# Picks kept in DRAM in gather order, a second search over 80 pairs, and fronts every 38 slots

## The diff under test

The sixteen sorted values of each half make 256 pairs. Now only 80 cells are formed, in four bands of (first row, rows, columns): the best 16 must lie in them. The place of a pick in a band is turned into row and column by comparisons. For tiles 1 to 5 the expert numbers and gates go to DRAM and are read back in the order in which the v rows are combined (nine loads a tile, from 128-byte runs), in place of regrouping copies on VectorE; the u gathers follow that order. Buffers hold two tiles of picks rather than five. A front takes 20 slots of stages and 18 of chunks, and the dense ticks are spread over slots 307 to 752.

```diff
+BANDS = ((0, 2, 16), (2, 2, 8), (4, 4, 4), (8, 8, 2))
+CELLS = sum(rows * width for _, rows, width in BANDS)
-STAGE_SLOTS = 24
-CHUNK_SLOTS = 32
+STAGE_SLOTS = 20
+CHUNK_SLOTS = 18
...
+        def ordered(t, n):
+            return n if t == 0 else n % SIDE * QUAD + n // SIDE
...
+                def store_picks(f):
+                    sp.wait_ge(idx_ready, f + 2)
+                    sp.dma_start(idx_dram[f], idx_out[:, :]).then_inc(picks_stored, 16)
+                    sp.wait_ge(gates_ready, f + 2)
+                    sp.dma_start(gates_dram[f], gexp[:, :, :].rearrange("p h k -> p (h k)")).then_inc(picks_stored, 16)
+
+                def load_picks(t):
+                    sp.wait_ge(picks_stored, 32 * t)
+                    if t >= 2:
+                        sp.wait_ge(v_used, PICKS // SIDE * (t - 1))
+                    sp.dma_start(idx[:, t % 2, :], idx_dram[t]).then_inc(picks_loaded, 16)
+                    for r in range(SIDE):
+                        rows, cols = slice(r * QUAD, (r + 1) * QUAD), slice(r * QUAD, (r + 1) * QUAD)
+                        sp.dma_start(idx_v[rows, t % 2, :].rearrange("p (c b) -> p c b", c=SIDE),
+                                     idx_dram[t][:, cols].rearrange("(c p) b -> p c b", c=SIDE)).then_inc(picks_loaded, 16)
+                        sp.dma_start(gates_v[rows, t % 2, :].rearrange("p (c b) -> p c b", c=SIDE),
+                                     gates_dram[t][:, cols].rearrange("(c p) b -> p c b", c=SIDE)).then_inc(picks_loaded, 16)
...
+                    f = (slot - FIRST_LATE) // SPAN
+                    if 1 <= f < GATHERED and slot == begins(f + 1):
+                        store_picks(f)
+                        if f == 1:
+                            load_picks(1)
+                    if t >= 0 and n == LAG + 4 and t + 2 < GATHERED:
+                        load_picks(t + 2)
...
                     def cell(g):
-                        return slice(g * TOPK * TOPK, (g + 1) * TOPK * TOPK)
+                        return slice(g * CELLS, (g + 1) * CELLS)
...
-                        link(dve.tensor_tensor(sums.rearrange("p (h i j) -> p h i j", i=TOPK, j=TOPK),
...
+                        for first, count, width in BANDS:
+                            band = cells[:, :, done:done + count * width].rearrange("p h (i j) -> p h i j", j=width)
+                            last = dve.tensor_tensor(
+                                band, v4[:, 0, h0:h1, first:first + count].unsqueeze(3).to_broadcast([P, G, count, width]),
+                                v4[:, 1, h0:h1, 0:width].unsqueeze(2).to_broadcast([P, G, count, width]), ALU.add)
...
-                        dve.tensor_scalar(bhalf[:, 0, picks], flat, 4, None, ALU.logical_shift_right)
-                        dve.tensor_scalar(bhalf[:, 1, picks], flat, 15, None, ALU.bitwise_and)
+                        for w, mask in enumerate((8, 4, 2, 1)):
+                            dve.tensor_scalar(bits_u[:, w, :], flat, mask, None, ALU.bitwise_and)
...
+                        dve.tensor_tensor(vals[:, h0:h1, 1:TOPK], vidx_f[:, h0:h1, 1:TOPK],
+                                          vidx_f[:, h0:h1, 0:TOPK - 1], ALU.subtract)
+                        link(dve.tensor_copy(bits, bits_u), 17 + pos)
+                        for w, (first, _, _) in enumerate(BANDS[1:]):
+                            bound = float(sum(rows * width for at, rows, width in BANDS if at < first))
+                            last = dve.scalar_tensor_tensor(bits[:, w, :], bhalf_f[:, 0, picks], bound, bits[:, w, :],
+                                                            ALU.is_lt, ALU.mult)
+                        link(dve.tensor_reduce(bhalf_f[:, 1, picks], bits.rearrange("p w n -> p n w"), AX, ALU.add),
+                             19 + pos)
...
-                        regroup(idx_v[:, kept_at, picks], idx[:, kept_at, picks]).then_inc(idx_v_ready, 1)
+                        if f == 0:
+                            dve.wait_ge(idx_ready, turn)
+                            regroup(idx_v[:, 0, picks], idx[:, 0, picks]).then_inc(idx_v_ready, 1)
...
-                        if f < GATHERED:
-                            regroup(gates_v[:, kept_at, picks], gexp[:, :, :].rearrange("p h k -> p (h k)")[:, picks]
+                        if f == 0:
+                            regroup(gates_v[:, 0, picks], gexp[:, :, :].rearrange("p h k -> p (h k)")[:, picks]
                                     ).then_inc(gates_ready, 1)
+                        elif f < GATHERED:
+                            dve.sem_inc(gates_ready, 1)
```

More of the change, by code:

```diff
@@ L45 @@
 MIX_STEPS = 3
-FRONT_STEPS = 25
-FIRST_STEPS = 19
+FRONT_STEPS = 28
+FIRST_STEPS = 22
+BANDS = ((0, 2, 16), (2, 2, 8), (4, 4, 4), (8, 8, 2))
+CELLS = sum(rows * width for _, rows, width in BANDS)
 FIRST_HEADS = 3
@@ L57 @@
 DT = DENSE * P
-KEPT = 5
+LOADS = 9
 HALF_KEYS = NKEYS // 2
@@ L1072, in retrieval_constants @@
     return dict(pwq=sb("pwq", [P, KC, D], F32), keys=sb("keys", [P, NKEYS], F32), ident=sb("ident3", [P, P], F32),
-                iota=sb("iota3", [P, NKEYS], F32), ln=sb("ln_rows3", [P, 4, D], F32), h1=sb("h1_tile", [P, D], F32),
+                iota=sb("iota3", [P, NKEYS + TOPK], F32), ln=sb("ln_rows3", [P, 4, D], F32), h1=sb("h1_tile", [P, D], F32),
                 consts_loaded=sem("consts3_loaded"), pwq_loaded=sem("pwq_loaded"), h1_loaded=sem("h1_loaded"))
@@ L1162, in _, with attend_and_retrieve @@
                     act.activation(destination(g), groups[g % 4][:, :], ACT.Copy).then_inc(group_copied, 1)
-def attend_and_retrieve(nc, h1_dram, h2_dram, peer_u, peer_uT, peer_v, out, tables, kept):
+def attend_and_retrieve(nc, h1_dram, h2_dram, idx_dram, gates_dram, peer_u, peer_uT, peer_v, out, tables, kept):
     with ExitStack() as ctx:
@@ L1174, in attend_and_retrieve @@
         iota16 = iota[:, 0:TOPK]
+        row_first = iota[:, NKEYS:NKEYS + TOPK]
         eps = sb("eps3", [P, 1], F32)
@@ L1188, in attend_and_retrieve @@
         comb = sb("comb", [P, QUAD], F32)
-        idx_v = sb("idx_v", [P, KEPT, PICKS], mybir.dt.int32)
-        gates_v = sb("gates_v", [P, KEPT, PICKS], F32)
-        idx = sb("idx", [P, KEPT, PICKS], mybir.dt.int32)
+        idx_v = sb("idx_v", [P, 2, PICKS], mybir.dt.int32)
+        gates_v = sb("gates_v", [P, 2, PICKS], F32)
+        idx = sb("idx", [P, 2, PICKS], mybir.dt.int32)
+        idx_out = sb("idx_out", [P, PICKS], mybir.dt.int32)
+        dense_picks = sb("dense_picks", [P, DENSE, 3, PICKS], F32)
         act_u = sb("act_u", [P, 2, TOPK], F32)
@@ L1238, in attend_and_retrieve @@
         h2_stored, h2_loaded = sem("h2_stored"), sem("h2_loaded")
+        picks_stored, picks_loaded = sem("picks_stored"), sem("picks_loaded")
         dense_loaded, dense_turned, dense_ready = sem("dense_h2_loaded"), sem("dense_turned"), sem("dense_ready")
@@ L1403, in gather_u @@
                     elif n == 0:
-                        pool.wait_ge(idx_ready, t + 2)
+                        pool.wait_ge(picks_loaded, 16 * LOADS * t)
+                    at = ordered(t, n)
                     if g >= U_RING:
@@ L1407, in gather_u @@
                     pool.indirect_dma_start(out=u_ring[:, g % U_RING, :], out_offset=None, in_=peer_u,
-                                            in_offset=bass.IndirectOffsetOnAxis(ap=idx[:, t % KEPT, n:n + 1], axis=0)
+                                            in_offset=bass.IndirectOffsetOnAxis(ap=idx[:, t % 2, at:at + 1], axis=0)
                                             ).then_inc(u_landed[g % U_RING], 16)
@@ L1414, in gather_v @@
                         pool.wait_ge(idx_v_ready, 1 if n == 0 else 2)
-                    elif n == 0:
-                        pool.wait_ge(idx_v_ready, t + 2)
+                    at = ordered(t, n)
                     if g >= V_RING:
@@ L1419, in gather_v @@
                     pool.indirect_dma_start(out=v_ring[:, g % V_RING, :], out_offset=None, in_=peer_v,
-                                            in_offset=bass.IndirectOffsetOnAxis(ap=idx_v[:, t % KEPT, n:n + 1], axis=0)
+                                            in_offset=bass.IndirectOffsetOnAxis(ap=idx_v[:, t % 2, at:at + 1], axis=0)
                                             ).then_inc(v_landed[g % V_RING], 16)
@@ L1529, in turn_dense @@
                     pe.wait_ge(picks_ready, DENSE)
-                    for w, kind in enumerate((idx_v, gates_v, idx)):
+                    for w in range(3):
                         for e in range(DENSE):
                             at = D + w * DT + e * P
-                            last = pe.transpose(wide[:, at:at + P], kind[:, (GATHERED + e) % KEPT, :].bitcast(F32),
-                                                ident[:, :])
+                            last = pe.transpose(wide[:, at:at + P], dense_picks[:, e, w, :], ident[:, :])
                     last.then_inc(picks_turned, 1)
@@ L1780, in weigh @@
                     dve.wait_ge(gelu_done, PHEADS * t + h + 1)
```

(87 more changed lines are left out.)

## What the kernel has to compute

```python
s_top, i_top = lax.top_k(scores, 16)               # 8 heads, two halves of 128 keys
cand = s_top[..., 0, :, None] + s_top[..., 1, None, :]   # 16 x 16 sums
best, c_idx = lax.top_k(cand.reshape(..., 256), 16)
i1 = take_along_axis(i_top[..., 0, :], c_idx // 16)
i2 = take_along_axis(i_top[..., 1, :], c_idx % 16)
expert = i1 * 128 + i2
gates = softmax(best)
act = einsum('bthkd,btd->bthk', u[expert], x)
out = einsum('bthk,bthkd->btd', gates * gelu(act), v[expert])
```

## Where the time went without the edit

| | before |
|---|---|
| median of 3 runs | 4158.03 us (4157.88 to 4165.16) |
| profiled execution | 4169.69 us, span 4167.9 us |
| busy PE / DVE / POOL | 3166.7 / 2198.2 / 1906.9 us |
| DMA moved by gathers | 805.40 MB, 52.1% of 16 engines' span |
| DMA moved by other queues | 268.36 MB, 17.0% |

### Profiler output for the unedited kernel

How to read it: one execution, slowest core, us unless ns; L and a number is a source line. 1 busy time by engine, 2 the same in 40 slices (tenths; PEclk the granted TensorE clock), 3 DMA queues, 4 the chain that set the end, 5 groups by cost and what they waited for, 6 DMA issues and landing times.

```text
span 4167.9 us, 39428 instructions
## 1 busy us (share of the span) xinstructions
PE 3166.7 (76%) x13938; PEld 1984.0 (48%) x13938; DVE 2198.2 (53%) x4634; ACT 839.8 (20%) x2473; POOL 1906.9 (46%) x1592
## 2 busy tenths in 40 slices
PE   8999969898795173645545463649999999999994
PEld 5778856566373030313122130328655558655551
DVE  2340057667203848585777768588334338333334
ACT  1320023232111121221212121212111112111111
POOL 1342200000000757676777777673655553555655
PEclk8999979999897586867777686856999996999997
DMA  2322241211140978898888989995999995999998
GB/s 83 121 91 98 79 174 59 72 45 59 65 189 6 335 275 315 308 332 312 319 313 318 347 308 325 335 333 167 393 409 409 410 409 198 367 409 410 409 409 308
DMA packets 313627, 1075.96 MB, mean 258 GB/s; under 512 B 33248, under 2 KB 56672, under 8 KB 311792
## 3 DMA queue, kind: packets, MB, share of 16 engines
q0 software_dynamic: 221184, 805.40, 52.1%
q1 hardware_dynamic: 92272, 268.36, 17.0%
HBM read 1037.46 MB, written 36.18 MB: 258 GB/s over the span
## 4 chain that ended last, share of the span: by engine, by line
PE 29%; DMA 11%; DVE 11%; POOL 9%; issue 6%; another core or an unknown queue 2%; ACT 1%; POOLq 0%; ACTq 0%; DVEq 0%
DMA u_ring<-in_u_dram,idx 6%; PE small L1561 6%; PE wide L1573 6%; PE acc L1451 6%; DMA v_ring<-in_v_dram,idx_v 5%; POOL v_ring L1419 5%; POOL u_ring L1407 5%; PE small L1549 4%; PE wide L1490 3%; DVE u_ring L1773 3%; PE small L1505 2%; PE wide L1476 2%; PE small L1458 1%; DVE work L1974 1%
## 5 line engine op out<-in xcount | busy, mean ns | idle before, releaser
L1407 POOL DMA_INDIRECT u_ring<-in_u_dram,idx x768 | 856.5, 1115 | 1267.5 <-DVE idx L1979 798.0
L1773 DVE CUSTOM_DVE_ANT_0 u_ring<-u_ring,h 128x1024 f32<-128x1024 f32 x768 | 933.4, 1223 | 742.5 <-DMA u_ring<-in_u_dram,idx 656.5
L1419 POOL DMA_INDIRECT v_ring<-in_v_dram,idx_v x768 | 900.5, 1173 | 570.4 <-PE acc L1451 340.4
L1451 PE MATMUL acc<-v_ring,spread_w 128*32 128x512 f32 x3072 | 525.7, 813 | 681.6 <-DMA v_ring<-in_v_dram,idx_v 609.9
L1451 PEld LDWEIGHTS acc<-v_ring,spread_w 128*32 128x32 f32 x3072 | 105.2, 133 | 1030.3 <-issue 910.1
L1561 PE MATMUL small<-pwq 128*128 128x256 f32 x2048 | 471.8, 384 | 1.6 <-ACT memory_tables L1698 1.6
L1573 PE MATMUL wide<-pwq,memory_tables 128*128 128x512 f32 x1024 | 463.4, 596 | 0.0
L1561 PEld LDWEIGHTS small<-pwq 128*128 128x128 f32 x2048 | 389.7, 192 | 123.0 <-issue 75.1
L1573 PEld LDWEIGHTS wide<-pwq,memory_tables 128*128 128x128 f32 x1024 | 191.7, 190 | 218.3 <-issue 213.6
L1641 ACT ACTIVATE spread_w<-comb,w_v 128x32 f32<-128x32 f32 x768 | 194.1, 311 | 268.0 <-PE acc L1451 125.2
L692 PE MATMUL mix_bank<-w_out,mixT 128*128 128x512 f32 x512 | 226.3, 598 | 2.4 <-ACT mixT L882 2.4
(11 more groups left out here) (286 smaller groups left out, 4130.6 us busy)
## 6 DMA issues: line engine op xcount, KB each, us to landing
pwq<-in_uT_dram SPq DMA_DIRECT2D x128, 512.0 KB
pwq<-in_v_dram SPq DMA_DIRECT2D x128, 512.0 KB
w_nat<-in_w_nat_dram SPq DMA_DIRECT2D x6, 2048.0 KB, 8.7
nat_dram<-stage SPq DMA_DIRECT2D x48, 256.0 KB, 2.2
u_ring<-in_u_dram,idx POOLq DMA_INDIRECT x768
v_ring<-in_v_dram,idx_v POOLq DMA_INDIRECT x768
scanT_dram<-stage SPq DMA_DIRECT2D x22, 512.0 KB, 2.9
w_tr<-in_w_tr_dram SPq DMA_DIRECT2D x18, 512.0 KB, 4.0
```

The lines of the kernel that those rows point to most:

```text
L1407: pool.indirect_dma_start(out=u_ring[:, g % U_RING, :], out_offset=None, in_=peer_u, in_offset=bass.IndirectOffsetOnAxis(ap=idx[:, t % KEP ...
L1419: pool.indirect_dma_start(out=v_ring[:, g % V_RING, :], out_offset=None, in_=peer_v, in_offset=bass.IndirectOffsetOnAxis(ap=idx_v[:, t % K ...
L1451: last = pe.matmul(acc[c * QUAD:(c + 1) * QUAD, half * 512:(half + 1) * 512], spread_w[:, slot, :], v_ring[:, slot, half * 512:(half + 1) ...
L1773: dve.tensor_tensor_reduce(out=row, in0=row, in1=h2[:, s, :], scale=1.0, scalar=0.0, op0=ALU.mult, op1=ALU.add, accum_out=act_u[:, (n // T ...
```

## Forecast, written ahead of the run

Slot pace in the fronts and full DMA engines at 409 GB/s behind them bound the kernel; 323 us paid, less 238 saved in seven fronts, less 30 given back, is 55 us longer: 4210 us, between 4130 and 4275.

## On the chip

New time over old: 1.0062, so slower.

The changed kernel takes 4190.66 us (median of 14 runs, 4178.3 to 4208.87) beside 4166.75 us for the kernel before on the same chip. The medians differ by 24 us; taken over all runs the ratio is 1.0062, 95% interval 1.0041 to 1.0083, some 26 us more. The profiled execution took 4198.34 us, its span is 4196.5 us.

The account below looks back on a forecast made before the run.

Parts of the forecast that it names:

- Behind the fronts a slot costs its bytes: Dense stretch: each of 126 slots moved there costs 1.05 MB at 409 GB/s, 2.56 us, in all 323 us.
- the two short stretches: Where one-hot products are built: bound by VectorE, they now carry seven more slots each, giving back some 30 us.
- A front is a chain and then a search: Each late front: stage chain 80 us for 20 slots, then search mostly on VectorE 73 us; 153 us in all.
- What the old front cost: Seven later fronts before the change: 56 slots at 3.35 us each, 187 us a front, 1313 us in all.
- The VectorE work saved: Search of each front: 80 cells save 7 us, regrouping copies 7, sums 1; small operations add about 3 us.
- The detour through memory costs little: Small loads of picks from DRAM come a tile ahead of use and cost little; no size given.
- The way to the other side: Fronts: stage chain shrinks with its gathers and combines; front 138 us, seven save 343, kernel 4108 us; faster 0.22.

## Afterwards

### Why the prediction was right on the side and twice too high

The forecast was 4210 us, 52 us more than the median then known; measured were 4190.66 us and, by the ratio to the kernel before, 0.62%, about 26 us more.

**The main cause.** A slot, that is a gather of u and one of v, was cheaper inside a front (attention, norm, key scores and the two top-16 searches of one tile) than it is behind the fronts, in the dense stretch, where all of u and v also stream through TensorE. The change moved 126 slots from the one to the other. Between the changed kernel and one with its new search but the old places (24 and 32 slots a front, dense products from slot 433), the seven fronts differ by 1321.3 - 1085.0 = 236 us, 1.9 us a slot, and the dense stretch by 1585.3 - 1285.0 = 300 us, 2.4 us a slot. These traces are from two chips; with the changed kernel's fronts as they ran on the other chip, 1071.6 us, it is 250 us and 2.0 us a slot, still less than 2.4. By the ratios that kernel stands at 0.9972 of the kernel before and the changed one at 1.0062, so the places cost 0.9%, some 37 us, and the rest of the change gives about 0.3% back. The new places alone, with the old search, took 4226.54 us, ratio 1.0199.

**Behind the fronts a slot costs its bytes: right.** Predicted were 126 x 2.56 = 323 us, less some 30 us that the two short stretches in which the one-hot masks are built give back; 302 us were measured, 9 more than that. At 409 GB/s the dense stretch's bytes, by my count, need 1146 us before and 1469 after, and it took 137 and 116 us more than that: 21 us came back. With half of each v block unloaded, 33.5 MB less, the stretch fell by 70 us, though no engine had less to do. That rate stands in this window of the changed kernel (PE, PEld, DVE, ACT, POOL busy, clock, DMA share, GB/s):

```profile
2700.00:2900.00 200.00, 169.52 (x698) 94.63 (x701) 81.68 (x145) 37.16 (x149) 130.46 (x118) 0.94 1.03 409
```

The Trainium skill, Perfetto Trace Analysis, section Roofline, says that a core running alone can pull more than its 358 GB/s share of the memory, bounded by its 16 DMA engines at about 435 GB/s. The trace agrees, with 409.

**A front is a chain and then a search: right, and its length with some luck.** I gave the stages 80 us for 20 slots and the search 73, in all 153; measured were 1085.0 / 7 = 155. Cut at the first search instruction, the two are 86.8 and 66.6 us: the stages were 7 us too low and the search 6 us too high, and the two errors cancel. The chain was 87.9 us before, at 24 slots (90.1, and 86.9 after, from its first ScalarE copy): taking four slots from it bought one to three us where I had ten, because its length is made of products, copies and norms in series, and VectorE is busy for only 34 of 90 us in it. Nearly all that a front lost came from the search, 100.6 us before. With half of the cross-attention's products left out the chain fell to 75.2 us, the search stayed, and the fronts lost 80.5 us in all. With four stage slots put back the chain grew by 4.9 us, 1.2 a slot, while the dense stretch lost 2.9 a slot.

**What the old front cost: five microseconds too low.** I took 187 us from the slot rate of one window; the seven took 1342.9 us, 192 each, in the trace of the kernel before. So 258 us were saved where I had 238: 20 us of the 26 by which the sum, 55 us, lies above the 28.6 us between the two traces. A term that I left out, the first front's shorter search, lets the slots start 11 us sooner, and the end is 5 us shorter; the dense stretch, 9 us dearer, goes against them. Such a term of 20 us is about what chips differ by, so its size holds for these two traces only.

**The VectorE work saved: right in size, wrong in what it buys.** I counted 12 us a front; VectorE's busy time in a front fell by 10 us, with the old places and with the new ones. But with the old places the late fronts did not get shorter by an amount that the runs can tell: the whole kernel gained 8 us at the median, no more than the first front's 12. With the new places they fell by 5 to 7 us each. With the old places the gathers hold the front, at 3.35 us a slot: VectorE waits 142 us for landing rows there, and even with half of the cross-attention's products left out the old front got at most 4.2 us shorter, against 11.5 for the new one. With the new places the search is VectorE's, and its 6 us are saved; but the regrouping copies came after the expert numbers, whose write already starts the next chain 0.3 us later, so their 7 us lay beside the chain, which took 85.1 us with them and 84.9 without. I had taken all 12 as time of the front.

**The detour through memory costs little: right.** The kernel with it at the old places is 0.3% faster than the kernel before, and POOL's idle time in the changed kernel between 1450 and 2520 us, 440 us, is spent on ring buffers (306 us) and on its own issuing (133 us) but for about one microsecond, so hardly any on picks. The detour was not run without the new search.

**The way to the other side.** I gave the fronts 138 us if the chain shrank with the gathers between its steps. It doesn't shrink for that reason, but 143.5 us a front is what it took with 11.5 us of products out of it, and there the new places cost nothing that the runs can tell: 0.9862 beside 0.9887 with the old ones.

What stays open is how the 116 us that the dense stretch takes beyond its bytes split between VectorE and TensorE, what sets the pace of the gathers in a front of 56 slots, and the size of the gain from 24 stage slots, whose 16 us by ratios have touching intervals.

### What to carry to other kernels

When work that needs the same bytes is interleaved with something else, price a unit of it in both places: the time that a stretch gets shorter per unit removed (1.9 to 2.0 us here) against the time that the other gets longer per unit added (2.4 us). A stretch held by a chain of dependent steps carries units more cheaply (four slots put back into the chain cost 1.2 to 1.7 us each and took 2.9 off the dense stretch, though the gain of the whole kernel, 16 us, is hardly clear of the noise), so try first to take units out of the part that an engine fills and to leave them in the chain. Copies that come after the write which releases the next step can lie off the path, even on the busiest engine: here the chain took 85.1 us with them and 84.9 without. And compare the stretches of two traces only as far as the chips agree: the same seven fronts took 1071.6 us on one and 1085.0 on another.

### What the runs showed of the hardware that was not expected

With little but the gathers running, the DMA engines were not full: in the windows of fronts of 56 slots shown above they moved 310 to 332 GB/s at a DMA share of 0.86 to 0.92, whether VectorE or TensorE had less to do, and 409 GB/s at 1.03 once blocks from the other queue ran beside them. Between 1450 and 2755 us of the kernel with the old places and the new search, 221 us of POOL's idle time ended for no reason that the profile shows but its own issuing, about 0.3 us ahead of each gather (721 times).

The search instructions over 80 cells took 239 ns against 297 for 128 and 422 for 256, so the saving is a little more than the line through the two wider ones gives, which at 80 cells stands at 250 ns. The sum over four bits in a transposed view (128x512 elements to 128x128) took 1038 ns, where the copy that makes the same 512 elements took 422 by its row:

```profile
L2015 DVE CAST work<-work 128x512 f32<-128x512 uint32 x7 | 3.0, 422 | 0.0
...
L2021 DVE TENSOR_REDUCE bhalf<-work 128x128 f32<-128x512 f32 x7 | 7.3, 1038 | 0.2
```
